# A two-block transformer kernel on one core: the gate products from one four-pass form to three single passes, and who makes the low parts of the weights

### What is the reference?

```python
u = rms_norm_2(h, norm1_g[l]) * (1 + sc1) + sh1
z = u @ w_in[l]
zq, zf, zi, zg, zca, zcb, zga, zgb = jnp.split(z, IN_SPLITS_2, axis=-1)
f = lb + (1.0 - lb) * jax.nn.sigmoid(zf)
o = hgrn2_chunkwise(heads(zq), heads(1.0 - f), heads(zi), heads(jnp.log(f)))
o = rms_norm_2(o, hg_norm_g[l])
y_a = (o * jax.nn.silu(zg)) @ w_a[l]
glu = zca * jax.nn.sigmoid(zcb)
cv = causal_depthwise_conv(glu, conv_w[l], conv_b[l])          # 31 taps
cv = jax.nn.silu(layer_norm(cv, conv_ln_g[l], conv_ln_b[l]))
y_b = cv @ w_b[l]
merged = jax.nn.sigmoid(zga) * y_a + jax.nn.sigmoid(zgb) * y_b
h = h + g1 * (merged @ w_out[l])
h = h + g2 * peer_layer(u2, peer_wq[l], peer_keys[l], peer_u[l], peer_v[l])
```

### What does the change do?

Gate products use `split_tile` with the high and low parts of u (`zu_hi`, `zu_lo`) and of the weights. ScalarE makes the highs of the gate halves four halves ahead. GpSimd makes all 24 gate lows, written over the float32 half in the ring (`ring_lo`), and, in the wide projection, the lows of every second half; VectorE keeps the others. VectorE no longer adds the shift to u. Its taps in the wide projection go from 3 and 4 to 5 a step. k_even has one buffer instead of two, and the arena is laid out anew. The pair table's blocks go from 2 a gate piece to 1 and 2, with 8 at the last one.

```diff
+GATE_BLOCKS = [1, 2] * 5 + [1, 8]
@@ GpSimd
-            each_piece(pool, piece + 1, FFN_P + 1, lambda piece, slot, turn: low(1, piece, slot, 1))
-
+            third = BASE["z"] + RAW + 4
+            each_piece(pool, piece + 1, third - piece - 1, lambda piece, slot, turn: low(1, piece, slot, 1))
             pool.wait_ge(half_used, half_number(1, BASE["z"] + RAW, 0))
             pool.memset(suf[:, :, :], 1.0).then_inc(suf_set, 1)
-            pool.wait_ge(z_ev, 4 * KT)
-            pool.wait_ge(f_done, KT + 1)
-            pool.tensor_tensor(qk, z[:, 3], key, ALU.mult).then_inc(qk_done, 1)
-            pool.wait_ge(lev_mm, len(LEVELS))
+            each_piece(pool, third, BASE["z_gate"] - third, lambda piece, slot, turn: low(1, piece, slot, 1))
+
+            for piece in range(BASE["z_gate"], BASE["w_b"]):
+                for e in range(2):
+                    low_in_ring(piece, e)
+                if piece == BASE["z_gate"]:
+                    pool.wait_ge(z_ev, 4 * KT)
+                    pool.wait_ge(f_done, KT + 1)
+                    pool.wait_ge(half_used, half_number(1, BASE["z_gate"] - 1, 2))
+                    pool.tensor_tensor(qk, z[:, 3], key, ALU.mult).then_inc(qk_done, 1)
...
+            def low_in_ring(piece, e):
+
+                slot = piece % RING
+                half = slot % 2 * 2 + e
+                c = slice(e * HALF, (e + 1) * HALF)
+                pool.wait_ge(hi_done, half_number(1, piece, e + 1))
+                pool.tensor_tensor(ring_lo[:, slot, c], ring[:, slot, c], high_parts(piece)[1][:, half, :], ALU.subtract
+                                   ).then_inc(second_lo if e else lo_done, 1)
@@ ScalarE
             def gate_copy(i):
 
-                if i % 2:
-                    act.wait_ge(used, BASE["z_gate"] + i // 2 + 1)
-                else:
-                    act.wait_ge(z_mm, i // 2 + 1)
+                act.wait_ge(half_used, half_number(1, BASE["z_gate"] + i // 2, i % 2 + 1))
                 act.activation(gates[:, i // KT, i % KT, :], ps[:, GATE_BANKS[i % 3], 0:SEQ], GATES[i // KT]).then_inc(z_ev, 1)
+                if i + 4 < 3 * KT:
+                    gate_high(i + 4)
@@ VectorE
-            norm(3, ..., between=[(1, lambda: z_low(0)), (4, lambda: z_low(1))])
+            norm(3, ..., between=[(1, lambda: low(1, BASE["z"] + 2, (BASE["z"] + 2) % RING))])
...
-            for k in range(KT):
-                dve.tensor_scalar(u[:, k, 0:SEQ], u[:, k, 0:SEQ], ada[:, k:k + 1], None, ALU.add).then_inc(u_done, 1)
...
             for n in range(2 * (BASE["z_gate"] - BASE["z"] - 2)):
-                if n >= 2:
-                    z_low(n)
+                if n >= 2 and n % 2 == 0:
+                    piece = BASE["z"] + 2 + n // 2
+                    low(1, piece, piece % RING)
                 if n % 4 == 3 and n // 4 < KT // 2:
                     unit_made(n // 4)
                 if n >= 3:
-                    conv(3 + n % 2)
+                    conv(5)
...
+                if n >= 2:
+                    dve.wait_ge(lev_mm, n)
                 if n in (1, 2):
-                    dve.tensor_tensor(k_even[:, buf], key, suf[:, :, :], ALU.mult).then_inc(lev_in, 1)
+                    dve.tensor_tensor(k_even, key, suf[:, :, :], ALU.mult).then_inc(lev_in, 1)
@@ TensorE
             def gate_piece(p):
                 piece = BASE["z_gate"] + p
-                slot = piece % RING
-                pe.wait_ge(landed[slot], piece // RING * 16 + 16)
                 for e in range(2):
                     i = 2 * p + e
                     pe.wait_ge(z_ev, 4 * KT + max(i - 2, 0))
-                    for b in range(KT):
-                        mm = pe.matmul(ps[:, GATE_BANKS[i % 3], 0:SEQ], blk(slot, e * KT + b), u[:, b, 0:SEQ],
-                                       start=(b == 0), stop=(b == KT - 1))
-                    mm.then_inc(used if e else z_mm, 1)
+                    split_tile(ps[:, GATE_BANKS[i % 3], 0:SEQ], 1, piece, piece % RING, e, SEQ, x=(zu_hi, zu_lo))
```

More of the change, by code:

```diff
@@ L69 @@
 FIRST_HEADS = 4
-HEAD_SLOTS = [3, 10, 8, 9]
+HEAD_SLOTS = [3, 5, 6, 7]
 MERGED_SLOT = 4
-OUT_SLOTS = [5, 6, 7, 0]
-NEW_SLOTS = {0: 1, 1: 2, 2: 5, 3: 6, 4: 7, 5: 0, 6: 4, 7: 3, 12: 10, 25: 8, 42: 9, 67: 11, 92: 12}
+OUT_SLOTS = [8, 9, 10, 0]
+NEW_SLOTS = {0: 1, 1: 2, 2: 8, 3: 9, 4: 10, 5: 0, 6: 4, 7: 3, 12: 5, 25: 6, 42: 7, 67: 11, 92: 12}
 GAIN_AFTER = 33
@@ L214, in program @@
             sb("pad", [P, to_boundary // 4])
+        ring_at = -(-nc.sbuf_base // 32) * 32
         ring = sb("ring", [P, RING, PIECE])
         h = sb("h", [P, KT, T])
+        u_at = -(-nc.sbuf_base // 32) * 32
         u_all = sb("u", [P, KT * T])
         u = u_all[:, :].rearrange("p (k t) -> p k t", t=T)
-        ARENA = 34816
+        ARENA = 36704
         arena_at = -(-nc.sbuf_base // 32) * 32
@@ L244, in parts @@
             return t[:, :, :], t[:, :, :].bitcast(F32)
+        ring_lo = nc.alloc_sbuf_tensor_at("ring_lo", [P, RING, PIECE], F32R, offset=ring_at)[:, :, :]
+        zu_lo = nc.alloc_sbuf_tensor_at("zu_lo", [P, KT, T], F32R, offset=u_at)[:, :, :]
         def C(name):
@@ L308, in program @@
         rinv = view(64)
+        causal = nc.alloc_sbuf_tensor_at("causal", [P, 2, P], BF16, offset=arena_at + 4 * spot[0])
+        view(P)
         assert spot[0] <= parts_end
@@ L329, in program @@
         assert spot[0] <= phase + 20 * T
+        o_h = suf
         place(zi_at + TT * D + KT * SEQ)
[L331 to L338, removed]
+        o_rms = view(2 * HEADS)
+        assert spot[0] <= split
+        place(split + 4 * HALF)
         sq2 = view(KT, SEQ)
         qk = sq2
-        o_rms = view(2 * HEADS)
-        o_h = suf
-        place(KT * SEQ)
+        k_even = view(KT, SEQ)
+        assert spot[0] == split + 8 * HALF
+        zu_hi, zu_hi_f = parts("zu_hi", KT, SEQ)
+        gates = view(3, KT, SEQ)
+        z_sq = gates[:, 2]
+        AT = view(HEADS, 3, P)
+        q_odd = view(2, KT * P)
+        assert spot[0] == ARENA
+        place(0)
+        cv_lo, _ = parts("cv_lo", KT, SEQ)
         late_hi, late_hi_f = parts("late_hi", 4, HALF)
-        cv_lo, _ = parts("cv_lo", KT, SEQ)
+        place(8 * D)
         cv_hi, cv_hi_f = parts("cv_hi", KT, SEQ)
-        assert spot[0] <= zi_at
         place(MERGED_SLOT * 2 * D)
         merge = view(KT, SEQ)
-        place(q_odd_at)
+        place(zi_at)
         o_hi, o_hi_f = parts("o_hi", KT, SEQ)
-        place(k_even_at)
-        late_lo, _ = parts("late_lo", 4, HALF)
-        place(AT_at)
         o_lo, _ = parts("o_lo", KT, SEQ)
@@ L390, in program @@
         z_shift = sb("z_shift", [P, 2 * RAW])
-        causal = sb("causal", [P, 2, P], BF16)
         top_u = sb("top_u", [P, TT, 2, TOPK], U32)
@@ L480, in program @@
         zi_ev = sem("zi_ev")
-        z_mm = sem("z_mm")
+        second_lo = sem("second_lo_done")
         z_ev = sem("z_ev")
@@ L558, in program, with high_parts @@
         GAPS.append(BASE["ffn2"] - BASE["w_out"])
-        GAPS.append(GAPS[1] + BASE["w_b"] - BASE["z_gate"])
         def half_number(part, piece, e):
             return (piece - GAPS[part]) * 2 + e
-        def w_parts(part):
-            return (late_hi, late_lo, late_hi_f) if part == 2 else (w_hi, w_lo, w_hi_f)
+        def high_parts(piece):
+            return (late_hi, late_hi_f) if isinstance(piece, int) and piece >= BASE["w_b"] else (w_hi, w_hi_f)
         def head_tile(n):
@@ L688, in _, with slot_free @@
             at += (KT // 2 - 2) * ADA_Q * ADA_BLOCKS
-            for part, end, each in (("ffn2", "z_gate", 1), ("z_gate", "w_b", 2), ("w_b", "w_out_2", 1)):
-                load_pieces(BASE[part], BASE[end], at, each)
-                at += (BASE[end] - BASE[part]) * each
+            load_pieces(BASE["ffn2"], BASE["z_gate"], at, 1)
+            at += BASE["z_gate"] - BASE["ffn2"]
+            def slot_free(piece):
+                if piece - RING < BASE["z_gate"]:
+                    sp.wait_ge(used, piece - (RING - 1))
+                else:
+                    sp.wait_ge(half_used, half_number(1, piece - RING, 2))
+            for piece in range(BASE["z_gate"], BASE["w_out_2"]):
+                slot_free(piece)
+                sp.dma_start(ring[:, piece % RING, :], a["stream"][piece]).then_inc(landed[piece % RING], 16)
+                each = GATE_BLOCKS[piece - BASE["z_gate"]] if piece < BASE["w_b"] else 1
+                for n in range(each):
+                    pair_up(at + n)
+                at += each
             def first_head(hd):
@@ L701, in _ @@
             assert at == N_BLOCKS
-            sp.wait_ge(half_used, half_number(2, BASE["w_a"], 0))
-            sp.wait_ge(o_lo_done, KT)
+            sp.wait_ge(half_used, half_number(1, BASE["w_a"], 0))
             for p in range(4):
@@ L708, in _ @@
                 turn = ring_turn(hd)
-                sp.wait_ge(used, turn - (RING - 1))
+                slot_free(turn)
```

(99 more changed lines are left out.)

### Where does the old version spend its time?

The page is one execution under the profiler, slowest core; times in us unless marked ns, Lnnn a source line. Parts: engine busy times, 40 slices in busy tenths (PEclk is TensorE's granted clock), DMA queues, the critical chain, the costliest instruction groups (busy, mean ns, idle before and its releaser), DMA issues.

```text
span 1588.5 us, 22804 instructions
## 1 busy us (share of the span) xinstructions
PE 1468.6 (92%) x8300; PEld 1127.3 (71%) x8300; DVE 1057.5 (67%) x2176; ACT 546.7 (34%) x1129; POOL 568.3 (36%) x383
## 2 busy tenths in 40 slices
PE   8999999999999999999999999898989897788687
PEld 7999997767999999999989994444444343333233
DVE  6655376776744328998984567785858585858556
ACT  5434353463544436452116242221212121212113
POOL 2455337220344441001001325455545445544442
PEclk9999999999999999999999999999999999989999
DMA  9888958997999997999955959999999999999996
GB/s 361 306 332 316 350 212 346 309 328 250 399 367 371 378 369 285 383 391 341 362 198 212 401 206 366 428 426 427 426 428 426 427 427 427 427 427 427 426 427 282
DMA packets 99814, 571.91 MB, mean 360 GB/s; under 512 B 11536, under 2 KB 11664, under 8 KB 50448
## 3 DMA queue, kind: packets, MB, share of 16 engines
q1 hardware_dynamic: 61056, 298.15, 50.9%
q0 software_dynamic: 37520, 268.47, 40.3%
q10 hardware_dynamic: 1152, 4.16, 0.7%
HBM read 569.67 MB, written 135.27 MB: 444 GB/s over the span
## 4 chain that ended last, share of the span: by engine, by line
PE 54%; DMA 24%; DVE 11%; SPq 5%; POOL 3%; issue 2%; ACT 1%; ACTq 0%; DVEq 0%; POOLq 0%
DMA arena<-pairs,eidx 15%; PE ps L2710 12%; PE ps L2096 8%; PE ps L2094 8%; PE ps L2095 8%; DMA ring<-pairs,eidx 6%; DVE arena L1619 3%; SPq L649 3%; PE ps L2183 2%; PE ps L2181 2%; PE ps L2182 2%; SPq L648 2%; POOL w_lo L739 2%; DMA arena<-in_ada 2%; PE ps L2601 2%
## 5 line engine op out<-in xcount | busy, mean ns | idle before, releaser
L2710 PE MATMUL ps<-arena 128*128 128x512 f32 x912 | 431.7, 627 | 82.3 <-ACT arena L1238 82.3
L2710 PEld LDWEIGHTS ps<-arena 128*128 128x128 f32 x912 | 178.0, 200 | 320.9 <-issue 205.5
L1948 DVE CUSTOM_DVE_ANT_0 arena<-arena 128x1024 f32<-128x1024 f32 x228 | 275.7, 1224 | 157.4 <-DMA arena<-pairs,eidx 157.3
L806 POOL DMA_INDIRECT arena<-pairs,eidx x227 | 269.1, 1185 | 288.5 <-PE ps L2710 244.8
L739 POOL TENSOR_TENSOR w_lo<-ring,w_hi 128x1024 fp32r<-128x1024 f32 x76 | 207.8, 2736 | 260.1 <-DVE w_lo L1291 176.1
L2094 PE MATMUL ps<-u_hi,w_hi 128*128 128x256 f32 (+1 forms) x912 | 259.5, 285 | 3.4 <-POOL w_lo L739 2.2
L2096 PE MATMUL ps<-u_hi,w_lo 128*128 128x256 f32 (+1 forms) x912 | 259.5, 285 | 0.0
L2095 PE MATMUL ps<-u_lo,w_hi 128*128 128x256 f32 (+1 forms) x912 | 259.1, 284 | 0.0
L826 ACT ACTIVATE w_hi<-ring 128x1024 fp32r<-128x1024 f32 x188 | 197.8, 1056 | 149.9 <-PE ps L2183 71.2
L2094 PEld LDWEIGHTS ps<-u_hi,w_hi 128*128 128x128 f32 x912 | 172.1, 189 | 5.1 <-issue 3.1
L2096 PEld LDWEIGHTS ps<-u_hi,w_lo 128*128 128x128 f32 x912 | 172.3, 189 | 0.0
(11 more groups left out here) (390 smaller groups left out, 2440.4 us busy)
## 6 DMA issues: line engine op xcount, KB each, us to landing
ring<-in_stream SPq DMA_DIRECT2D x121, 1024.0 KB, 7.1
pairs<-in_peer_u SPq DMA_DIRECT2D x128, 512.0 KB, 7.8
pairs<-in_peer_v SPq DMA_DIRECT2D x128, 512.0 KB, 9.0
arena<-in_ada SPq DMA_DIRECT2D x32, 768.0 KB, 6.6
arena<-in_stream SPq DMA_DIRECT2D x8, 1024.0 KB, 10.2
arena<-pairs,eidx POOLq DMA_INDIRECT x227, 17.3
h<-in_x_t SPq DMA_DIRECT2D x2, 544.0 KB, 5.1
ring<-in_stream SPq DMA_DIRECT2D x2, 512.0 KB, 7.3
```

The costliest lines, as they stand in the source:

```text
L806: pool.indirect_dma_start(slot_of(n), None, pairs, own).then_inc(landing(n)[0], 16)
L1948: dve.tensor_tensor_reduce(row, row, hf[:, n % HEAD_ROWS // TOPK, :], 1.0, 0.0, ALU.mult, ALU.add, dots[:, n % HEAD_ROWS:n % HEAD_ROWS + 1 ...
L2710: mm = pe.matmul(ps[:, Y_BANKS[j // TOPK] + half, :], diag[:, n % DIAGS, :], slot_of(n)[:, D + half * 512:D + half * 512 + 512], start=(hd ...
```

### How long did it take before?

| | |
|---|---|
| median of 3 runs | 1588.83 us (1588.33 to 1591.2) |
| span of the profiled execution | 1588.5 us |
| TensorE (PE) busy | 1468.6 us, 92% |
| VectorE (DVE) busy | 1057.5 us, 67% |
| ScalarE (ACT) busy | 546.7 us, 34% |
| GpSimd (POOL) busy | 568.3 us, 36% |
| chain that ended last | PE 54%, DMA 24%, DVE 11%, DMA issue 5%, POOL 3% |

### What was expected?

The prediction took TensorE to set the pace of the projection, gates and products, with VectorE nearly as full. Its sum was 1589 + 36 - 3 + 17, about 1638 us, range 1606 to 1664.

### Did it help?

Change in run time: +3.0%.

| | before | after |
|---|---|---|
| median | 1588.69 us (4 runs) | 1636.55 us (4 runs, 1631.75 to 1639.82) |
| ratio of the times | 1 | 1.0299, 95% interval 1.0279 to 1.032 |
| span of the profiled execution | 1588.5 us | 1636.1 us |
| wide projection, 618 us to its end | 102.6 us | 125.9 us |
| gates and levels: ScalarE's first copy of zi (720.73 and 744.05 us) to the first product with w_b (852.34 and 895.93 us) | 131.6 us | 151.9 us |

The change makes the kernel slower by 3%, some 48 us; the forecast was 1638 us. The two stretches in the table hold 23.3 + 20.3 = 43.6 us of the 47.6 us between the profiled executions. At 601 us the execution after was 1.4 us ahead of the one before, so counted from the same instruction the projection grew by 24.7 us.

The account below looks back on a forecast made before the run.

Parts of the forecast that it names:

- What bounds the stretch: Wide projection, gates and products behind them: TensorE sets the pace, VectorE is nearly as full (87.07 and 89.62 us busy).
- Projection: Wide projection: VectorE and GpSimd in turn need 7.8 us a piece against TensorE's 5.6; 17 pieces lose about 36 us.
- the additions to u: Start of the wide projection stage: VectorE's additions to u go, which saves an estimated 3 us.
- Gates and levels: Behind the projection: a loss of 15 to 20 us, cheaper gate passes included, entered in the sum as 17.
- 62 us of turns: Behind the projection: GpSimd's 24 lows and the product take 62 us of turns with VectorE, which has 49 taps less.
- 14 us of VectorE's slack: Behind the projection: VectorE's 14 us of slack, with some overlap in its PSUM operations, was to absorb part of the turns.
- The gain that was there to be had: Gates: a piece costs TensorE 5.6 us instead of 7, twelve lose about 16; without contention the end is near 1570 us.
- The rival: Taps slip between GpSimd's reads, TensorE keeps the pace and the kernel ends at 1570 us; chance of faster 0.09.
- The gather stage only starts later: Gather stage: it only starts later, with no term of its own in the sum.
- One of its readings: VectorE's two-input form of 256 columns waits for GpSimd too: 2655 ns at most against a median of 490.

### Why was the prediction right?

The main cause of the 3% is that GpSimd's new subtractions and VectorE's two-input operations take turns at SBUF. With GpSimd kept busy as long by fills that read nothing, and every wait left in place, the kernel took 1576.97 us instead of 1636.55, 0.7% under the kernel before (0.9931, interval 0.9906 to 0.9956). The Trainium skill, "SBUF — State Buffer", section on the two separate sides, has it as a lock on a port pair that the two share, held for a whole instruction, which a VectorE operation with two SBUF inputs needs only against a GpSimd operation that reads SBUF. The traces agree: ten taps took 6.17 us beside a GpSimd subtraction and 4.04 us beside fills of the same length.

- What bounds the stretch: TensorE, with VectorE nearly as full. Right. The projection's VectorE time went from 93.9 us of 102.6 to 124.9 of 125.9, and TensorE's idle time there from 1 to 21 us.
- Projection: forecast 7.8 us a piece and 36 us lost, with 3 us back for the additions to u. Measured 7.23 us a piece, and the stretch grew by 23.3 us. This term of the sum, 36 - 3 = 33 us, was 10 us too large: the sum took the whole 2.4 us of GpSimd from VectorE, where 2.1 were lost, took 0.42 us for a tap of 0.40, and took TensorE's own piece for 5.6 us where it needs 5.7; and seven of the stretch's last ten taps slid into the next one. With GpSimd's lows in the projection and the five taps a step put alone into the kernel before, the stretch grew by 21 us and the kernel took 1608.88 us.
- Gates and levels: forecast a loss of 15 to 20 us, cheaper passes included. Measured 20.3 us, just over. VectorE was busy for 137.6 us of the 151.9 us, 24.3 more than before although it had 42 taps (about 17 us) fewer: about 41 of GpSimd's 75 us fell on it, where the prediction counted 62 us of turns and had overlap and 14 us of VectorE's slack take part of them. The slack took little: VectorE was idle for 18.3 us in the kernel before, 17.7 of them behind 811 us, after its last tap, and still for 14.3 us after the change. No row shows the 14 us. With VectorE making all lows of the projection again, and the gates as changed, the kernel took 1630.83 us.
- The gain that was there to be had: forecast 16 us (twelve times 1.4 is 17) from passes of 0.117 us, an end near 1570 us without the collision. With the fills, the gates and levels took 117.8 us against 131.6 before, and the whole 1576.97 us. Right in kind, and 7 us short in the total.
- The rival, taps that slip in between GpSimd's reads: 0.09 was given to it. They do slip in where GpSimd pauses, and one at a time where it doesn't: at the start of the gates ten taps took 23.20 us. That is no way round, since what VectorE gains there GpSimd's queue loses: eight of its subtractions in a row, from 827.37 us on, took 29.43 us, 3.7 us each in place of 2.4.
- "The gather stage only starts later": its start moved by 45.0 us (GpSimd's first work for it from 924.29 to 969.32 us), the end by 47.6. The 2.6 us between are within what single executions differ by: the four of the changed kernel lie 8 us apart.
- One of its readings was wrong: it gave a duration of 2655 ns to the two-input form of 256 columns. That duration belongs to an instruction of 272 columns, at 226 to 229 us; the eight of 256 columns in that line took 472 to 485 ns. The conclusion holds all the same, as another two-input form of 256 columns took 2.58 us at 413.71 us, beside GpSimd's subtraction of 2.46 us at 413.54, and 0.41 us alone.

What the prediction did not name is the clock. In the gates' stretch the granted clock was 0.83 on average, so part of TensorE's time was at 1.2 GHz instead of 2.4, behind idle time of up to 15 us; the first group of level products took 7.06 us, where the fourth group of the kernel before took 3.68:

```profile
762.56 7.06 PE L2531 MATMUL ps<-arena 128*128 128x64 f32 x32 [6.88 <-DVE arena L1675]
```

```profile
783.17 3.68 PE L2502 MATMUL ps<-arena 128*128 128x64 f32 x32
```

The lower clock cost little. In that stretch VectorE waited for TensorE once, for 2.9 us. At its end, where TensorE makes up the chain of waits, part of the work ran at 1.2 GHz in the kernel before as well. The chain after (start, length, what), with one group of level products at a clock of 0.59 on average and one at full clock:

```profile
857.93 6.12 PE ps L2531 x32
874.11 3.52 PE ps L2531 x32
```

and before, a group and a gate piece at 0.76 and 0.77, then a gate piece at full clock:

```profile
810.52 4.95 PE ps L2502 x32
815.47 9.12 PE ps L2487 x32
831.57 6.96 PE ps L2487 x32
```

After, the low clock costs 2.6 us there and 0.9 in the gate piece behind it (6.6 us in place of 5.7), before 1.4 + 2.2 us: the same. The pair table and DMA do not look like a cause: the busy share of DMA fell from 0.96 to 0.75 in the projection. The new spread of the pair table's blocks was not tried alone, but it stayed in place with the fills.

The total came out within 2 us, closer than its parts, and that is luck: the projection's term was 10 us too large, the gates' about 3 too small, and what lay outside the two stretches added 4. The terms as written add up to 1639 and not 1638 us.

### What carries over to other kernels?

Before work goes to GpSimd because it is idle, see what VectorE does in those microseconds: if GpSimd's operation reads SBUF and VectorE's reads two inputs there, their times nearly add (here 2.1 of GpSimd's 2.4 us fell on VectorE). What hid GpSimd was VectorE's idle time and its operations with an operand in PSUM: one of 128x2048 took 2.27 us beside GpSimd's subtractions and 2.28 us without them. Find the price in the trace at hand, in an operation of VectorE that ran beside one of GpSimd and took longer than its neighbours by about the rest of GpSimd's. Here that was one row of 3.63 us among rows of 1.23 us: 2.40 us longer, where 2.55 us were left of GpSimd's product. In the products ahead of the projection, from 430 to 470 us of the kernel before, GpSimd's lows hold nothing up: they start as VectorE's own low ends (435.50 and 435.42 us), take 2.41 us, and VectorE waits some 3.1 us for TensorE in each piece anyway.

### What did the runs show that had not been expected?

Fills are not free for every operation of VectorE. Beside GpSimd's fills the two-input taps kept their 0.40 us, but the one-input operation that starts a convolution (128x256, one input in SBUF) took up to 1119 ns instead of 402 to 414. The line's durations, ns min/median/max, with the fills and then in the kernel before:

```profile
L1662 DVE TENSOR_SCALAR arena<-arena,cols x8: 411/677/1119, 621.4 to 732.5; 128x256 f32<-128x256 f32 x8
```

```profile
L1614 DVE TENSOR_SCALAR arena<-arena,cols x8: 402/406/414, 626.0 to 771.9; 128x256 f32<-128x256 f32 x8
```

The same page of the Trainium skill, "SBUF — State Buffer", in its section "Who interferes with whom", counts an operation of VectorE in a 2-port mode among those that need the shared pair against any operation of GpSimd, which fits the two rows; whether this line ran in such a mode no run here shows.

The second surprise is how unevenly the turns fall when GpSimd's queue is full: beside one subtraction every 7.2 us VectorE lost 2.1 us a piece, but beside seven reads in a row, from 740.79 to 760.60 us, it finished eight taps, 3.2 us of work, in 20 us, and TensorE stood still for 6.9 us before the first level product.
